# A hybrid decoder layer on eight cores: loads and engine assignment in the first stage

## The diff under test

Five things are changed, all in the first stage. The norm weight is loaded as one row and spread over the partitions by two fp32 products with a row of ones; ScalarE copies one half of the result from PSUM, VectorE the other. The three bf16 parts of the gate weight are made in a 128x64 layout and put in their rows by six small DMAs, in place of a replicated 128x512 weight and a mask per part. The gate, key, query and value weights are laid out contiguously on the host. ScalarE runs a small Square first, before it waits for x. ScalarE copies the key rows of the halo, in place of VectorE. The first gate product is split by tile and put between the transposes.

```diff
@@ sp_gla
+    sp.dma_start(out=m.ngrow, in_=m.ng_d).then_inc(s["ng_in"], 16)
     x_load(0)
+    sp.dma_start(out=m.w2f, in_=m.w2_d).then_inc(s["w2_in"], 16)
     sp.dma_start(out=m.ident, in_=m.cbf_d[:, 0:128]).then_inc(s["cbf_in"], 16)
-    sp.dma_start(out=m.ngb, in_=m.ng_d).then_inc(s["ngb_in"], 16)
     x_load(1)
     x_load(2)
-    for dst, src in ((m.w2rep, m.w2_d), (m.parts, m.parts_d), (m.gbT, m.gb_d)):
-        sp.dma_start(out=dst, in_=src).then_inc(s["w2_in"], 16)
     x_load(3)
+    sp.dma_start(out=m.gbT, in_=m.gb_d).then_inc(s["gb_in"], 16)
+
+    sp.wait_ge(s["w2zero"], 1)
+    for row, part in ((0, 0), (16, 1), (32, 2), (64, 0), (80, 1), (96, 0)):
+        sp.wait_ge(s["w2part"], (1, 3, 4)[part])
+        sp.dma_start(out=m.w2s[row:row + 16, :].rearrange("r (k n) -> r k n", n=64), in_=m.w2p[:, part, :]).then_inc(
+            s["w2s_in"], 16)
     sp.wait_ge(s["wk_in0"], 16)
@@ pe_gla
-    pe.wait_ge(s["cbf_in"], 16)
+    def norm_gain():
+        pe.wait_ge(s["ones"], 1)
+        pe.wait_ge(s["ng_in"], 16)
+        for k in range(2):
+            pe.matmul(m.banks[k], lhsT=m.ones, rhs=m.ngrow[:, 512 * k:512 * k + 512], start=True, stop=True).then_inc(
+                s["ng_ps"], 1)
...
+    def first_gate_rows(t):
+
+        pe.wait_ge(s["hT"], t + 1)
+        for c in range(8):
+            mm = pe.matmul(m.banks[4][:, t * 128:(t + 1) * 128], lhsT=m.Wglr[:, c, :], rhs=m.hT_of(t)[:, c, :],
+                           start=(c == 0), stop=(c == 7), skip_group_check=True)
+        if t == 3:
+            mm.then_inc(s["glr_ps"], 1)
...
-    for t in X_STEPS[0]:
+    norm_gain()
+    pe.wait_ge(s["cbf_in"], 16)
+    x_transposes(0)
+    pe.wait_ge(s["wglr"], 1)
+    for t in range(1, 4):
         x_transposes(t)
-    pe.wait_ge(s["wglr"], 1)
-    gate_rows(0, m.banks[4])
+        first_gate_rows(t - 1)
+    first_gate_rows(3)
+    pe.wait_ge(s["ngb"], 2)
     k_proj(0)
-    pe.wait_ge(s["w2part"], 7)
+    pe.wait_ge(s["w2s_in"], 96)
     logits(0)
@@ act_gla
-    for t in range(4):
+    def key_rows(u):
+        tv = m.bankb[(2, 5)[u % 2]][:, 0:512].rearrange("p (i t) -> p i t", t=128)
+        act.wait_ge(s["kt_ps"], u + 1)
+        act.activation(out=m.kd4[u // 4][:, :, (u % 4) * 128:(u % 4 + 1) * 128], in_=tv, func=AF.Copy).then_inc(s["ktk"], 1)
+
+    act.wait_ge(s["g_zero"], 2)
+    act.activation(out=m.nr[4], in_=m.nr[0], func=AF.Square).then_inc(s["x_warm"], 1)
+    stats(0)
+    act.wait_ge(s["ng_ps"], 1)
+    act.activation(out=m.ngb[:, 0:512], in_=m.banks[0], func=AF.Copy).then_inc(s["ngb"], 1)
+    for t in range(1, 4):
         stats(t)
     gate_rows(0, m.banks[4])
     gate(0)
@@ act_gla, in the loop over units u
         gate(u + 1)
         if u % 4 == 2:
             gate_rows(u // 4 + 1, m.banks[4])
+        if u >= 1:
+            key_rows(u - 1)
         for t in X_STEPS[2 + u]:
             stats(t)
@@ dve_gla, weight_parts
-        high = m.ek[0].bitcast(BF16)[:, 0:512]
-        mid = m.ek[1].bitcast(BF16)[:, 0:512]
...
+        high, mid, low = (m.w2p[:, k, :] for k in range(3))
+        v.wait_ge(s["w2_in"], 16)
+        v.tensor_copy(out=high, in_=m.w2f).then_inc(s["w2part"], 1)
         v.wait_ge(s["w2part"], 1)
...
-        v.tensor_scalar(out=m.w2s, in0=high, scalar1=m.parts[:, 0:1], scalar2=None, op0=ALU.mult).then_inc(s["w2part"], 1)
...
+        v.tensor_tensor(out=low, in0=m.w2f, in1=mid, op=ALU.subtract).then_inc(s["w2part"], 1)
@@ dve_gla
-    v.wait_ge(s["ngb_in"], 16)
+    v.wait_ge(s["wgl_in"], 16)
+    v.tensor_copy(out=m.Wglr.rearrange("p c (r n) -> p c r n", n=16),
+                  in_=m.Wgl.unsqueeze(2).to_broadcast([128, 8, 8, 16])).then_inc(s["wglr"], 1)
+    v.wait_ge(s["ng_ps"], 2)
+    v.tensor_copy(out=m.ngb[:, 512:1024], in_=m.banks[1]).then_inc(s["ngb"], 1)
+    v.wait_ge(s["ngb"], 2)
     normalise(0)
+    weight_parts()
     normalise(1)
     rows(0)
     normalise(2)
     rows(1)
-    v.wait_ge(s["wgl_in"], 16)
-    v.tensor_copy(out=m.Wglr.rearrange("p c (r n) -> p c r n", n=16),
-                  in_=m.Wgl.unsqueeze(2).to_broadcast([128, 8, 8, 16])).then_inc(s["wglr"], 1)
     normalise(3)
     rows(2)
     rows(3)
-    weight_parts()
+    v.wait_ge(s["gb_in"], 16)
+    v.tensor_scalar(out=m.negb, in0=m.gbT, scalar1=-1.0, scalar2=None, op0=ALU.mult).then_inc(s["negb"], 1)
@@ dve_gla, in the loop over units u
-        if u >= 1:
-            key_rows(u - 1)
@@ pool_gla
-    pool.dma_start(out=m.Wgl, in_=columns(m, 0, 8, C_GLR, 16)).then_inc(s["wgl_in"], 16)
+    pool.dma_start(out=m.Wgl, in_=m.wgl_d).then_inc(s["wgl_in"], 16)
     pool.wait_ge(s["x_in1"], 16)
-    pool.dma_start(out=m.Wkg[:, :, 0:128], in_=columns(m, 0, 8, C_KG, 128)).then_inc(s["wk_in0"], 16)
-    pool.dma_start(out=m.Wkg[:, :, 128:512], in_=columns(m, 0, 8, C_KG + 128, 384)).then_inc(s["wk_in1"], 16)
+    pool.dma_start(out=m.Wkg[:, 0], in_=m.wkg_d[:, 0]).then_inc(s["wk_in0"], 16)
+    pool.dma_start(out=m.Wkg[:, 1:4], in_=m.wkg_d[:, 1:4]).then_inc(s["wk_in1"], 16)
```

More of the change, by code:

```diff
@@ L141, in dram @@
         self.trif_d = din("trif", [128, 128], F32)
-        self.ng_d = din("ng", [128, D], F32)
+        self.ng_d = din("ng", [1, D], F32)
         self.png_d = din("png", [128, D], F32)
@@ L147, in dram @@
         self.gn_d = din("gnb", [128, 256], F32)
-        self.w2_d = din("w2rep", [128, 512], F32)
-        self.parts_d = din("parts", [128, 3], F32)
+        self.w2_d = din("w2", [128, 64], F32)
         self.gb_d = din("gbT", [128, 4], F32)
+        self.wgl_d = din("wgl", [128, 8, 16], F32)
+        self.wkg_d = din("wkg", [128, 4, 8, 128], F32)
+        self.wqg_d = din("wqg", [128, 8, 512], F32)
+        self.wvg_d = din("wvg", [128, 8, 1024], F32)
         self.w_in = din("w_in", [D, 10256], F32)
@@ L184, in sbuf @@
         self.gnb = self.alloc("gnb", [128, 256], F32)
-        self.w2rep = self.alloc("w2rep", [128, 512], F32)
-        self.parts = self.alloc("parts", [128, 3], F32)
+        self.glrest = self.alloc("glrest", [128, 512], F32)
         self.gbT = self.alloc("gbT", [128, 4], F32)
@@ L233, in sbuf_gla @@
         second = self.wbuf[1].rearrange("p c n -> p (c n)")
-        self.Wkg = second[:, 0:4096].rearrange("p (c n) -> p c n", c=8)
+        self.Wkg = second[:, 0:4096].rearrange("p (h c n) -> p h c n", h=4, c=8)
         self.Wqg = second[:, 4096:8192].rearrange("p (c n) -> p c n", c=8)
@@ L273, in sbuf_gla @@
         self.kd = [[k[:, i] for i in range(4)] for k in self.kd4]
+        self.w2f = late[:, 0, 0:128].bitcast(F32)
+        self.w2p = late[:, 0, 128:320].rearrange("p (k n) -> p k n", k=3)
+        self.ngrow = vg.rearrange("p a b -> p (a b)").bitcast(F32)[0:1, :]
+        self.ones = am.rearrange("p a b -> p (a b)").bitcast(F32)[0:1, 0:128]
         self.xt += [ubst.rearrange("p a c t -> p (a c t)").bitcast(F32), self.U.rearrange("p h e -> p (h e)")]
@@ L344 @@
 SIGNALS = (
-    "cbf_in", "mask_in", "ngb_in", "w2_in", "const_b", "pos_in", "x_in0", "x_in1", "x_in2", "x_in3", "wgl_in", "wk_in0", "wk_in1", "wq_in", "wv_in", "w1_in", "w2_in0", "w2_in1", "w2_in2",
-    "x_sq", "x_ln", "x_rs", "xn", "x_tr", "hT", "hT_in0", "hT_in1",
+    "cbf_in", "mask_in", "ng_in", "w2_in", "gb_in", "const_b", "pos_in", "x_in0", "x_in1", "x_in2", "x_in3", "wgl_in", "wk_in0", "wk_in1", "wq_in", "wv_in", "w1_in", "w2_in0", "w2_in1", "w2_in2",
+    "x_warm", "x_sq", "x_ln", "x_rs", "xn", "x_tr", "hT", "hT_in0", "hT_in1",
     "posf", "ang", "angstep", "angle", "table",
@@ L354 @@
     "st_out0", "st_out1", "st_out2", "nat_in0", "nat_in1", "nat_in2",
-    "u_st0", "u_st1", "u_in0", "u_in1", "u_in2", "u_in3", "g_zero", "w2part", "negb", "wglr", "glr_ps", "glr", "glrd", "glrb", "glrc", "lgt_ps", "ef",
+    "u_st0", "u_st1", "u_in0", "u_in1", "u_in2", "u_in3", "g_zero", "ones", "ng_ps", "ngb", "w2zero", "w2part", "w2s_in", "negb", "wglr", "glr_ps", "glr", "glrd", "glrb", "glrc", "lgt_ps", "ef",
     "sp", "cum", "nr", "ek", "eq", "dec", "k_ps", "q_ps", "ktT", "qtT", "kt_ps", "ktk", "kd_in0", "kd_in1", "kd_in2", "kd_in3", "gt_ps", "gt", "s_ps", "u0", "sb0",
@@ L695, in k_proj @@
         for c in range(8):
-            mm = pe.matmul(bank, lhsT=m.Wkg[:, c, h * 128:(h + 1) * 128], rhs=hs[c], start=(c == 0), stop=(c == 7))
+            mm = pe.matmul(bank, lhsT=m.Wkg[:, h, c, :], rhs=hs[c], start=(c == 0), stop=(c == 7))
         mm.then_inc(s["k_ps"], 1)
@@ L1155, in act_gla @@
         decays(u)
+        if x == 0:
+            key_rows(15)
         halo_rows(2 * x)
@@ L1392, in dve_gla @@
     v = nc.vector
+    v.memset(m.ones, 1.0).then_inc(s["ones"], 1)
     v.memset(m.rmask, 1.0).then_inc(s["g_zero"], 1)
     v.memset(m.nr[0], 0.0).then_inc(s["g_zero"], 1)
+    v.memset(m.w2s, 0.0).then_inc(s["w2zero"], 1)
     v.wait_ge(s["g_zero"], 2)
@@ L1398, in weight_parts @@
     def weight_parts():
-        high = m.ek[0].bitcast(BF16)[:, 0:512]
-        mid = m.ek[1].bitcast(BF16)[:, 0:512]
-        v.wait_ge(s["w2_in"], 48)
```

(38 more changed lines are left out.)

## The program it belongs to

```python
h = _rmsnorm(x, norm_g[i])                       # rows of 1024, fp32
proj = h @ w_in[i]                               # w_in: 1024 x 10256
qa, ka, va, za, qg, kg, vg, glr, zg, gate_a, gate_b = jnp.split(proj, split_idx, axis=-1)
...
logit = (glr @ w_g2 + b_g)                       # glr: 16 columns, w_g2: 16 x 512
lg = jax.nn.log_sigmoid(logit) / 16              # per key channel, 4 heads x 128
# chunks of 64 tokens; state (128 x 256 per head):
cum = jnp.cumsum(lg, axis=2)
o_inter = jnp.einsum('bhid,bhde->bhie', q * jnp.exp(cum), state)
...
new_state = jnp.exp(last[:, :, 0, :])[..., None] * state + \
    jnp.einsum('bhjd,bhje->bhde', k * jnp.exp(last - cum), v)
```

## Baseline

| | before |
|---|---|
| median of 3 runs | 1198.57 us (1197.71 to 1206.12) |
| profiled execution, span of the slowest core | 1195.5 us (cores: 1188.1 to 1195.5) |
| PE busy | 1090.2 us (91%) |
| DVE (VectorE) busy | 685.3 us (57%) |
| ACT (ScalarE) busy | 563.3 us (47%) |
| POOL (GpSimd) busy | 141.0 us (12%) |
| DMA moved | 111.81 MB in 202935 packets |

### One profiled run, no edit

The page is one execution under the profiler, slowest core; times in us unless marked ns, Lnnn a source line. Parts: engine busy times, 40 slices in busy tenths (PEclk is TensorE's granted clock), DMA queues, the critical chain, the costliest instruction groups (busy, mean ns, idle before and its releaser), DMA issues.

```text
span 1195.5 us, 22349 instructions; the slowest of 8 cores (1188.1 to 1195.5 us)
## 1 busy us (share of the span) xinstructions
PE 1090.2 (91%) x6351; PEld 551.1 (46%) x6476; DVE 685.3 (57%) x1335; ACT 563.3 (47%) x1311; POOL 141.0 (12%) x179
## 2 busy tenths in 40 slices
PE   3676989889769999999999999989999999999997
PEld 1332444444435666655554454434444444444443
DVE  5887247666855666665656667624433333347765
ACT  3765447656534655656666555534321111124322
POOL 1000005434510000000000000120003111000011
PEclk9888999999989999999999999999999999999999
DMA  9676538711047322245524796692217855019633
GB/s 209 161 143 115 116 61 140 139 49 43 27 71 107 58 50 55 50 81 87 84 54 81 120 134 125 110 152 41 36 71 77 98 73 66 2 33 226 148 123 124
DMA packets 202935, 111.81 MB, mean 94 GB/s; under 512 B 165696, under 2 KB 190528, under 8 KB 202816
## 3 DMA queue, kind: packets, MB, share of 16 engines
q1 hardware_dynamic: 148352, 67.87, 26.9%
q0 software_dynamic: 54464, 42.51, 23.7%
HBM read 91.30 MB, written 16.84 MB: 90 GB/s over the span
## 4 chain that ended last, share of the span: by engine, by line
PE 66%; DVE 11%; ACT 7%; DMA 7%; issue 7%; DVEq 1%; ACTq 0%; SPq 0%; POOL 0%; POOLq 0%
PE bank L545 17%; PE bank L921 9%; PE bank L881 6%; DMA kqT<-kqn 6%; PE bank L916 5%; PE bank L938 5%; PE bank L957 5%; PE bank L755 3%; PE bank L732 2%; PE bank L914 2%; PE bank L696 2%; PE bank L569 2%; PE bank L563 1%; PE bank L947 1%; ACT PT L1046 1%
## 5 line engine op out<-in xcount | busy, mean ns | idle before, releaser
L545 PE MATMUL bank<-wbuf,hTo 128*128 128x512 bf16 x1119 | 261.3, 380 | 3.3 <-DVE kqn L1317 0.8
L545 PEld LDWEIGHTS bank<-wbuf,hTo 128*128 128x128 bf16 x1152 | 128.8, 119 | 98.9 <-issue 1.2
L1046 ACT ACTIVATE PT<-bank 128x512 bf16<-128x512 f32 x192 | 104.3, 597 | 35.6 <-PE bank L571 35.4
L921 PE MATMUL bank<-hTo,wfc 128*128 128x512 bf16 x496 | 117.5, 379 | 0.8
L1202 ACT ACTIVATE sg<-bank 128x512 f32<-128x512 f32 x64 | 38.2, 597 | 152.0 <-PE bank L921 152.0
L1303 DVE TENSOR_REDUCE ssq<-sqs 128x8 f32<-128x512 f32 x117 | 79.7, 681 | 26.7 <-ACT sqs L1035 24.7
L545 PE MATMUL bank<-wbuf,hTh 128*128 128x512 bf16 x331 | 81.6, 389 | 2.4 <-DVE kqn L1317 1.7
L881 PE MATMUL bank<-hTo,wbuf 128*128 128x512 bf16 x374 | 82.5, 379 | 0.9 <-issue 0.4
L1316 DVE TENSOR_TENSOR tr<-bank,rs 128x128 f32<-128x128 f32 x117 | 34.1, 292 | 80.2 <-ACT rs L995 79.8
L993 ACT ACTIVATE rs<-ssq 128x8 f32<-128x8 f32 x117 | 24.5, 209 | 117.6 <-DVE ssq L1303 117.2
L921 PEld LDWEIGHTS bank<-hTo,wfc 128*128 128x128 bf16 x512 | 50.1, 98 | 60.4
(11 more groups left out here) (211 smaller groups left out, 1953.8 us busy)
## 6 DMA issues: line engine op xcount, KB each, us to landing
wbuf<-w_in POOLq DMA_DIRECT2D x26, 512.0 KB, 6.9
xt<-xs SPq DMA_DIRECT2D x18, 512.0 KB, 5.2
xr<-xs SPq DMA_DIRECT2D x16, 512.0 KB, 4.2
out<-of POOLq DMA_DIRECT2D x16, 512.0 KB, 2.9
scr<-ost SPq DMA_DIRECT2D x32, 130.0 KB, 2.1
nat<-scr SPq DMA_DIRECT2D x32, 130.0 KB, 3.5
ubst<-xs SPq DMA_DIRECT2D x8, 512.0 KB, 4.9
scru<-ubb POOLq DMA_DIRECT2D x16, 256.0 KB, 2.4
```

The costliest lines, as they stand in the source:

```text
L545: mm = pe.matmul(m.banks[tile % 4], lhsT=m.hsrc(b.L0, 128, b.d, c), rhs=W[:, c, :], start=(c == 0), stop=(c == 7))
L921: mm = pe.matmul(B[2 * p + 1], lhsT=wt[:, goff + c, :], rhs=m.hTo[:, c, tok], start=(c == 0), stop=(c == 7))
L1046: act.activation(out=m.PT[e % 4], in_=m.banks[4 + which], func=AF.Exp, scale=0.125).then_inc(s["ex"], 1)
```

## Expected

The prediction took one chain to bound the start, VectorE (8.52 of 10 us) as fullest in the halo units, and TensorE from 120 us; 4.5 plus 5 us, 9.5 off 1198.6, gave 1189 us, range 1182 to 1196.

## On the chip

New time over old: 0.9952, so close to no change.

| | before | after |
|---|---|---|
| median | 1199.64 us (14 runs) | 1193.99 us (14 runs) |
| ratio of the two | | 0.9952, 95% interval 0.9937 to 0.9968 |
| profiled execution, slowest core | 1195.5 us | 1192.9 us (run of 1194.48 us) |
| mean of the 8 cores' spans in it | 1192.7 us | 1185.6 us |
| DVE busy | 685.3 us | 678.9 us |

The kernel is 0.48% faster, with 0.32 to 0.63% in the interval: about 5.7 us. The time is that of the slowest core, and the cores differ by 15 us within the changed kernel's profiled execution, so the two pages of the slowest cores (a different core each time) are 2.6 us apart, while the mean core gained 7.1 us.

The account below looks back on a forecast made before the run.

Parts of the forecast that it names:

- the start: Before the first logits: earlier x tiles, split gate product and smaller weight split were to gain 4.5 us in sum.
- the halo units: From 27 to 105 us: taking 16 key-row copies off VectorE was to gain 5 us.
- the fourth x tile: In the start: ready at 15.03 us before, it should be ready about 2 us earlier.
- hiding most of the gate product under the transposes: In the start: most of the 3.57 us product hides there; about 2.5 us gained after the first key product.
- The forecast's deduction for the first key product: In the start: this product, about as long as the 3.57 us gate product, then stands ahead of the logits.
- VectorE's work on the weight: In the start: the weight split held the gate split until 24.89 us; shrunk, it no longer holds anything.
- The first normalise: In the start: at about 8 us instead of 9.02, still waiting for ScalarE's copy of half the norm weight.
- the ring of steps from logits to transposes: Halo units: logits, gate, sums, rows, normalise, transposes; VectorE's 16 x 0.425 = 6.8 us of copies lie in it.
- the statistics ready about when VectorE is: Halo units: ScalarE's statistics now end about when VectorE is ready, so 5 of the 6.8 us count.
- its way to the other side: Halo units: ScalarE's copies delay the statistics in every unit, 9.6 us back against 4.5 gained, ending at about 1204 us.
- the gain of the start reach the end: From 120 us on TensorE is busy nearly all the time, so whatever the start gains should reach the end.

## Review

### Why the prediction got the size of the start right and that of the halo units wrong

The main cause of the measured outcome is the shorter way to the first gate exponential: it starts at 23.6 us in place of 28.1 (mean of 8 cores), and with that part of the change alone, the key-row copies back on VectorE, the kernel took 0.9977 of the time before (0.996 to 0.9995) and its mean core 4.4 us less over 10 runs (1189.5 against 1193.9). The copies' move alone gave a ratio of 0.9998 (0.998 to 1.0017) and 0.3 us of the mean core. The whole change took 0.9952 (0.9937 to 0.9968), 1193.99 us. The forecast was 1189 us, range 1182 to 1196, from 9.5 us gained: 4.5 in the start and 5 in the halo units. About 5.7 were measured.

**The start, 4.5 us forecast, 4.5 measured.** The forecast had the fourth x tile about 2 us earlier, since 768 KB of constants leave the queue ahead of it. The fourth normalise came 1.9 us earlier, and with 512 of the 768 KB put back it lost 1.5 of them. It had 2.5 us from hiding most of the gate product under the transposes; with the product in one piece again, the gate exponential started 2.6 us later. That the sum came out to the tenth is in part luck. The end of the gate product came 4.9 us earlier (19.4 in place of 24.3 us, means of 8 cores), 2.1 from the tiles' last copy out of PSUM and 2.8 from the product's split by tile, which is more than forecast. The forecast's deduction for the first key product, taken as about as long as the gate product (3.57 us), did not come: seven of its eight matmuls took 1.67 us on the slowest core, and it was over before the logits could start. What was deducted in its place is a wait that the forecast did not have. The six small DMAs that put the gate weight's parts in their rows landed last on seven of the eight cores: the logits start 0.80 us after VectorE is done with the parts of the gate rows (mean), and 0.15 us on the core without this wait, so these DMAs cost about 0.65 us. The forecast also let VectorE's work on the weight hold those parts until 24.89 us before; it held them by only some 0.2 us (from the end of the gate product to the end of the parts 3.1 us before, 2.9 after). With the product over at 19.4 us, the old work on the weight, which ran until 24.7 us on the profiled core, would have been in the way; that is read from the rows, and no run put it back. The first normalise, forecast at about 8 us, came at 8.3 on the mean and at 8.97 on the profiled core; on all cores it waited for ScalarE's copy of its half of the norm weight, which runs behind the first tile's statistics.

**The halo units, 5 us forecast, about 2 measured.** This is the step that failed. The forecast took all 16 copies off VectorE at their duration of 0.425 us, put these 6.8 us into the ring of steps from logits to transposes that sets the pace of the units, and counted 5 of them as gain, with the statistics ready about when VectorE is. From the first gate exponential to the first halo state product, the units took 89.5 us before and 89.4 with the copies back on VectorE. With the full copies on ScalarE they took 87.3 in the changed kernel, and 88.3, 87.7, 88.2 and 86.5 in four other kernels that have them there (the move alone, the copy behind the statistics, the gate product whole, the norm weight loaded as 512 KB): a mean of 87.6, 1.9 us less. One execution of each was traced, and with the same copies they differ by 1.8 us. The forecast was wrong in two places.

First, the copy's duration was taken for the time that VectorE spends on it. Consecutive VectorE instructions overlap in the trace. Core 2, before and then after (start us, us, instruction):

```profile
63.01 0.16 DVE L1452 SCALAR_TENSOR_TENSOR nr<-ef,nr 128x1 f32<-128x1 f32 x1 [0.18 <-DVE ef L1448]
63.12 0.42 DVE L1486 COPY ubb<-bank 128x512 bf16<-128x512 bf16 x1
63.46 0.68 DVE L1441 COPY hTh<-bank 128x1024 bf16<-128x1024 bf16 x1
```

```profile
66.85 0.16 DVE L1489 SCALAR_TENSOR_TENSOR nr<-ef,nr 128x1 f32<-128x1 f32 x1 [0.18 <-DVE ef L1485]
66.96 0.69 DVE L1478 COPY hTh<-bank 128x1024 bf16<-128x1024 bf16 x1
```

The copy lasts 0.42 us, but the next instruction starts 0.34 us after it (63.12 to 63.46; the same in all 72 places, of 128, where the rows come next, over the eight cores). Without the copy, the rows follow 0.11 us behind the small sum, where the copy stood. So 16 copies are worth 5.4 us at most, not 6.8.

Second, VectorE waits more where it works less. From the running sum of unit 0 to that of unit 15 (means of 8 cores; 13 of the 16 copies lie between):

| | length | VectorE busy | VectorE idle |
|---|---|---|---|
| before | 76.2 | 66.5 | 9.7 |
| copies back on VectorE | 75.2 | 66.5 | 8.7 |
| changed | 73.1 | 62.7 | 10.4 |
| copies' move alone | 74.5 | 62.6 | 11.9 |
| copy behind the statistics | 74.3 | 62.7 | 11.7 |
| gate product whole | 73.9 | 62.6 | 11.3 |
| norm weight loaded | 72.7 | 62.5 | 10.2 |

The copies' move takes 3.8 us off VectorE. Like for like, 1.7 us of that come back as waits with the new start (8.7 to 10.4 us idle) and 2.2 with the old one (9.7 to 11.9). The largest part of them is in front of the running sums, which need the gate exponentials: 0.7 us more with the new start (2.7 to 3.4) and 1.4 with the old one (2.9 to 4.3). What VectorE waits for in the changed kernel's slowest core, from 25 to 98 us (us in total, times, longest):

```profile
DVE ef L1485 <- ACT ef L1119: 5.1, 5, 2.6
DVE nr L1489 <- DVE ef L1485: 2.0, 11, 0.2
DVE wbuf L1473 <- ACT ssx L1094: 1.3, 2, 0.7
DVE qtT L1473 <- ACT ssx L1094: 1.1, 2, 0.6
DVE wbuf L1504 <- PE bank L723: 0.6, 1, 0.6
```

The explanation that the forecast had as its way to the other side, that ScalarE's copies delay the statistics, was tested and is not it: with the copy behind the statistics the units took 87.7 us, and with three quarters of every copy left out, the first eleven units took 54.4 us in place of 55.0, where ScalarE had 2.9 us less to do. What the length of the units does go with is TensorE's granted clock. Over the eight cores of the changed kernel and of two others with the same copies (the move alone, and the copy behind the statistics), the stretch from the sum of unit 4 to that of unit 8 grew by 0.38 us for each us that it spent at the lower of the two levels (1.2 in place of 2.4 GHz), with a correlation of 0.996. In the next stretch, to unit 11, the correlation is 0.98, but in the first and the last four units it is 0.50 and 0.87 only. From unit 4 to 8 the changed kernel spent 1.4 us at that level and the kernel before 4.5; from unit 8 to 11 it was 4.5 against 2.4, and there the changed kernel took 14.2 us against 13.7. With no time at the lower level, the fitted lines give 18.3 us for units 4 to 8 with the copies on ScalarE, and 18.9 with them on VectorE (16 cores, before and with the copies put back); for units 8 to 11, 12.2 and 12.7. That is about 0.15 us per unit for a copy that holds VectorE for 0.34. Why the other half does not come through isn't settled: the units go round short steps on three engines, and no run here took one of the others out.

**To the end.** The forecast let the gain of the start reach the end, and it does: the mean core is 6.7 us ahead at the first halo state product and 7.1 at the last instruction. One pair of traces would not show this, as the rest of the kernel varies by 2 to 3.4 us: with the copies back on VectorE the traced mean core was 4.2 us ahead at the halo state product and 1.8 at the end, and with the copies' move alone 0.7 ahead and then 2.7 behind. The mean core over the runs shows it: the new start alone gained 4.4 us, and the new start with the copies moved behind the statistics 7.5 (1186.4 against 1193.9). So the copies' move is worth about 3 us with the new start and 0.3 without it (the means have standard errors of 0.2 to 0.8 us); what makes this difference isn't settled. The time shows 5.7, and it is that of the slowest of eight cores. A core's span grows with its time at the lower clock: 0.53 us per us in the changed kernel (correlation 0.82), where cores spent 32.5 to 56.5 us at it and took 1177.7 to 1192.9 us.

### What to carry to other kernels

Put a moved instruction into the sum with the time from its start to the next one's start on that engine, not with its duration, and count only part of it where the engine already waits in every round: here 6.8 us of durations were 5.4 us of engine time and about 2 us of gain in the stage. A product that has to wait for the last of several tiles is worth splitting by tile (2.6 us here), and constants that stand ahead of the first data in a queue delay that data (512 KB: the fourth tile by 1.5 us). When the metric is the slowest of several cores that differ by 1%, read stages from the mean of all cores; the two slowest cores alone would have shown 7.8 us at the first halo state product (119.8 and 112.0 us) and 2.6 at the end.

### What the runs showed of the hardware

GpSimd's memset of 128x1536 bf16 (1.40 us) held up VectorE's cast of 64x512 fp32 to bf16, both in SBUF: 2.2 to 2.4 us on all eight cores in place of 0.424. The subtraction in front of the cast, which reads PSUM and ran beside a memset too, kept its 0.69 us. The Trainium skill, SBUF — State Buffer, Who interferes with whom, says that a VectorE cast in a 2-port mode and GpSimd block each other fully, not in part. The trace agrees: on core 2 the cast starts 0.79 us into one memset, at 82.98 us, and ends at 85.19, 0.28 us after the last one. That last memset began at 83.51 us, after the cast, and still went ahead of it.

Of the two weights of the first units that were laid out contiguously, one landed sooner and one did not. Loads within the first 30 us on the slowest core, before and then after (KB, us from issue to landing):

```profile
wbuf<-w_in POOLq DMA_DIRECT2D x1, 256.0 KB, 5.0
...
Wgl<-w_in POOLq DMA_DIRECT2D x1, 32.0 KB, 13.5
```

```profile
wbuf<-wkg POOLq DMA_DIRECT2D x1, 256.0 KB, 7.8
Wgl<-wgl POOLq DMA_DIRECT2D x1, 32.0 KB, 5.3
```

The gate weight, in 64-byte runs before, landed in 4.7 us in place of 13.1 on the mean of the eight cores. For the 256 KB of the first head's key weight, in 512-byte runs before, the slowest cores mislead: the eight cores have 5.0 to 8.8 us before and 4.7 to 8.1 after, 7.1 and 6.9 on the mean. Other transfers ran beside both, so which part of this is the layout is open.
